# PEER decoder trunk: expert-row gathers read their indices in place in unrolled code, and top-k routing is cut in four parts between dot batches

## What was changed

GpSimd's u-gathers of units 1 to 7 are written out, without the loop, and each takes its index from `idx` itself. The staging copies and their waits are gone; `gather_v` keeps its own. VectorE's dot batches of units 1 to 7 are written out too. `top16` becomes `top8`, one half of it at a call, and `route` has four parts: the first eight of the keys; the second eight and the candidate sums; both halves of the candidates' top 16 and the gate; the index arithmetic. Part u of the routing of unit n + 2 follows batch u of unit n. In unit 0, part 0 of the routing of unit 2 follows batch 1, part 1 follows batch 2, and parts 2 and 3 follow batch 3. The wait for `pickT_done` moves from the routing of unit 5 to that of unit 6. `weigh` at the end of a token tile stays behind the last dot batch.

```diff
@@ GpSimd
-            def gather_u(t, col, batch, half, it=0, stride=0, rows=range(RING)):
-                if rows[0] == 0:
-                    stage_u(t, col, batch, half, it, stride)
-                for r in rows:
-                    pool.wait_ge(slot_free, it * (stride * RING) + batch * RING + r + 1)
-                    pool.sem_inc(gathers_begun, 1)
-                    pool.indirect_dma_start(
-                        out=ring[:, r, :], out_offset=None, in_=peer_u.rearrange("l e d -> (l e) d"),
-                        in_offset=bass.IndirectOffsetOnAxis(ap=idxs[:, half, r:r + 1], axis=0),
-                    ).then_inc(rows_in[r], 16)
-            def stage_u(t, col, batch, half, it, stride):
-                pool.tensor_copy(idxs[:, half, :], idx[:, t, bass.ds(it * (stride * RING) + col, RING)]
-                                 ).then_inc(idx_staged, 1)
-                pool.wait_ge(idx_staged, it * stride + batch // BATCHES * BATCHES + batch + 1)
+            def gather_u(l, row):
+                t, col = divmod(row, PICKS)
+                r = row % RING
+                pool.wait_ge(slot_free, l * JOBS + row + 1)
+                pool.sem_inc(gathers_begun, 1)
+                pool.indirect_dma_start(
+                    out=ring[:, r, :], out_offset=None, in_=peer_u.rearrange("l e d -> (l e) d"),
+                    in_offset=bass.IndirectOffsetOnAxis(ap=idx[:, t, col:col + 1], axis=0),
+                ).then_inc(rows_in[r], 16)
...
-                for n, (j, t) in enumerate(UNITS[1:], 1):
+                for n in range(1, len(UNITS)):
                     unit_routed(n)
-                    with pool.Fori(0, UB // 2) as it:
-                        for half in range(2):
-                            gather_u(t, 2 * TOPK * j + half * RING, b0 + n * UB + half, half, it, 2)
+                    for row in range(n * UB * RING, (n + 1) * UB * RING):
+                        gather_u(l, row)
@@ VectorE
-            def top16(n, vals, out_v, out_i):
-                for half in range(2):
-                    eight = slice(8 * half, 8 * half + 8)
+            def top8(n, vals, out_v, out_i, half):
+                eight = slice(8 * half, 8 * half + 8)
...
-            def route(l, n, heads=range(2)):
+            def route(l, n, heads=range(2), parts=range(4)):
...
-                top16(2 * H, scores.rearrange("p (c k) -> p c k", k=NKEYS), top_, topi_)
...
+                if 0 in parts:
+                    v.wait_ge(rt_moved, len(UNITS) * l + T * j + t + 1)
+                    top8(2 * H, scores, top_, topi_, 0)
+                if 1 in parts:
+                    top8(2 * H, scores, top_, topi_, 1)
...
+                if 2 in parts:
+                    for half in range(2):
+                        top8(H, cand_, best_, pos_[:, 0, :].rearrange("p (h k) -> p h k", h=H), half)
...
+                if 3 not in parts:
+                    return
...
-                if t and j:
+                if n >= PH // 2 + 2:
                     v.wait_ge(pickT_done, T * l + 1)
...
                     dot_batch(0, b * RING, b0 + b)
                     if b == 0:
                         route(l, 1)
-                route(l, 2)
+                    else:
+                        route(l, 2, parts=((0,), (1,), (2, 3))[b - 1])
                 for n, (j, t) in enumerate(UNITS[1:], 1):
-                    with v.Fori(0, UB // 2) as it:
-                        for half in range(2):
-                            dot_batch(t, 2 * TOPK * j + half * RING, b0 + n * UB + half, it, 2)
+                    for u in range(UB):
+                        dot_batch(t, 2 * TOPK * j + u * RING, b0 + n * UB + u)
+                        if n + 2 < len(UNITS):
+                            route(l, n + 2, parts=(u,))
                     if j == PH // 2 - 1:
                         weigh(l, t)
-                    if n + 2 < len(UNITS):
-                        route(l, n + 2)
```

More of the change, by code:

```diff
@@ L482, in gather_v @@
                 pool.tensor_tensor(idxs[:, n % 2, :], picks, picks, ALU.add).then_inc(idx_staged, 1)
-                pool.wait_ge(idx_staged, it * 2 + (2 * l + 1) * BATCHES + t * TB + n + 1)
+                pool.wait_ge(idx_staged, it * 2 + l * BATCHES + t * TB + n + 1)
                 for r in range(RING):
@@ L498, in _ @@
             for l in range(DEPTH):
-                b0 = l * BATCHES
                 def unit_routed(n):
@@ L506, in early @@
                     for row in rows:
-                        b, r = divmod(row, RING)
-                        gather_u(0, b * RING, b0 + b, b % 2, rows=range(r, r + 1))
+                        gather_u(l, row)
                 for i in range(1 if l else 0, len(STREAM[l])):
@@ L1209, in unit_rest @@
                                 oT_hi[at_].bitcast(F32), ALU.subtract).then_inc(ot_rest, 1)
-            def top16(n, vals, out_v, out_i):
-                for half in range(2):
-                    eight = slice(8 * half, 8 * half + 8)
+            def top8(n, vals, out_v, out_i, half):
+                eight = slice(8 * half, 8 * half + 8)
+                for j in range(n):
+                    last = v.max(out_v[:, j, eight], vals[:, j, :])
+                step(last)
+                for j in range(n):
+                    last = v.max_index(out_i[:, j, eight], out_v[:, j, eight], vals[:, j, :])
+                step(last)
+                if half == 0:
                     for j in range(n):
-                        last = v.max(out_v[:, j, eight], vals[:, j, :])
+                        last = v.match_replace(vals[:, j, :], out_v[:, j, eight], vals[:, j, :], LOWEST)
                     step(last)
[L1218 to L1224, removed]
-            def route(l, n, heads=range(2)):
+            def route(l, n, heads=range(2), parts=range(4)):
                 j, t = UNITS[n]
                 H, h0 = len(heads), heads[0]
-                scores = sc[:, j, t, 2 * NKEYS * h0:2 * NKEYS * (h0 + H)]
+                scores = sc[:, j, t, 2 * NKEYS * h0:2 * NKEYS * (h0 + H)].rearrange("p (c k) -> p c k", k=NKEYS)
                 top_, topi_, topf_ = top[:, 0:2 * H], topi[:, 0:2 * H], topf[:, 0:2 * H]
@@ L1234, in route @@
                 hot_, key_ = hot[:, 0:H * TOPK], key[:, :, 0:H * TOPK]
-                v.wait_ge(rt_moved, len(UNITS) * l + T * j + t + 1)
-                top16(2 * H, scores.rearrange("p (c k) -> p c k", k=NKEYS), top_, topi_)
[L1237 to L1243, removed]
-                at_ = slice(TOPK * (2 * j + h0), TOPK * (2 * j + h0 + H))
-                v.tensor_tensor(gate[:, t, at_].rearrange("p (h k) -> p h k", h=H), best_,
-                                best_[:, :, 0:1].broadcast_to([P, H, TOPK]), ALU.subtract).then_inc(gate_sub, 1)
+                at_ = slice(TOPK * (2 * j + h0), TOPK * (2 * j + h0 + H))
+                if 0 in parts:
[3 more added lines that the diff above has]
+                    top8(2 * H, scores, top_, topi_, 1)
+                    v.tensor_copy(topf_, topi_)
+                    halves = top_.rearrange("p (h c) k -> p h c k", c=2)
+                    step(v.tensor_tensor(cand_.rearrange("p h (i j) -> p h i j", j=TOPK),
+                                         halves[:, :, 0, :].unsqueeze(3).broadcast_to([P, H, TOPK, TOPK]),
+                                         halves[:, :, 1, :].unsqueeze(2).broadcast_to([P, H, TOPK, TOPK]), ALU.add))
+                if 2 in parts:
+                    for half in range(2):
+                        top8(H, cand_, best_, pos_[:, 0, :].rearrange("p (h k) -> p h k", h=H), half)
+                    v.tensor_tensor(gate[:, t, at_].rearrange("p (h k) -> p h k", h=H), best_,
+                                    best_[:, :, 0:1].broadcast_to([P, H, TOPK]), ALU.subtract).then_inc(gate_sub, 1)
+                if 3 not in parts:
+                    return
                 v.tensor_scalar(pos_[:, 1, :], pos_[:, 0, :], 4, None, ALU.logical_shift_right)
```

## The program it belongs to

```python
def chunk(xc):                                   # 128 tokens
    q = (xc @ w_q).reshape(T, P_HEADS, 2, P_HALF)
    sc = einsum('thcd,hckd->thck', q, subkeys)
    s_top, i_top = top_k(sc, 16)                 # of 128 keys, both halves
    cand = s_top[:, :, 0, :, None] + s_top[:, :, 1, None, :]
    cand_idx = i_top[:, :, 0, :, None] * 128 + i_top[:, :, 1, None, :]
    best, pos = top_k(cand.reshape(T, P_HEADS, 256), 16)
    e = take_along_axis(cand_idx.reshape(T, P_HEADS, 256), pos).reshape(T, 128)
    g = softmax(best).reshape(T, 128)
    act = gelu(einsum('ted,td->te', u[e], xc))
    return einsum('te,ted->td', g * act, v[e])
```

## Baseline

| what | value |
|---|---|
| median of 3 runs | 3603.18 us (3601.34 to 3604.1) |
| the profiled execution's own time | 3596.89 us |
| its span | 3594.7 us |
| VectorE busy | 2703.1 us (75%) |
| GpSimd busy | 2078.0 us (58%) |
| TensorE busy | 2057.3 us (57%) |
| dots, L1277, both layers | 512, 1186.5 us busy; VectorE idle ahead of them 45.8 us, 29.6 of it for gathered rows |
| u-gather issue on GpSimd, L468, both layers | 512, 964.8 us busy; idle ahead 360.6 us |
| staging copies on GpSimd, L475, 450 to 1200 us | 28, 1225 ns each |
| share of time that the DMA engines are busy, 680 to 690, 690 to 700 and 710 to 720 us | 1.01, 0.46, 1.00 |

### One profiled run, no edit

How to read it: one execution, slowest core, us unless ns; L and a number is a source line. 1 busy time by engine, 2 the same in 40 slices (tenths; PEclk the granted TensorE clock), 3 DMA queues, 4 the chain that set the end, 5 groups by cost and what they waited for, 6 DMA issues and landing times.

```text
span 3594.7 us, 38882 instructions
## 1 busy us (share of the span) xinstructions
PE 2057.3 (57%) x11260; PEld 1846.3 (51%) x11260; DVE 2703.1 (75%) x3790; ACT 939.1 (26%) x2025; POOL 2078.0 (58%) x1446
## 2 busy tenths in 40 slices
PE   7888620013102699997899898510023003799995
PEld 7767520013102588886888777510013003688884
DVE  3754999999999855556466656999999999755556
ACT  3544200049403400000455433100069205300000
POOL 4336877767787444343644356877767786434343
PEclk9999765555555699998899999855555556799997
DMA  6344889999999899998545455889999998899996
GB/s 208 112 135 138 319 313 376 374 366 375 377 403 338 304 373 368 362 384 324 181 148 152 130 169 167 295 356 375 374 364 373 376 396 318 318 371 371 368 383 249
DMA packets 260466, 1094.82 MB, mean 305 GB/s; under 512 B 25728, under 2 KB 26368, under 8 KB 193280
## 3 DMA queue, kind: packets, MB, share of 16 engines
q0 software_dynamic: 147456, 805.37, 57.7%
q1 hardware_dynamic: 110880, 283.15, 23.3%
q10 hardware_dynamic: 2016, 4.93, 0.4%
HBM read 1090.73 MB, written 2.10 MB: 304 GB/s over the span
## 4 chain that ended last, share of the span: by engine, by line
DVE 44%; DMA 21%; PE 15%; issue 9%; POOL 7%; ACT 2%; DVEq 0%; POOLq 0%; SPq 0%; ACTq 0%
DVE ring L1277 23%; DMA vring<-in_peer_v_dram,idxs 18%; DVE ps L1324 6%; PE ps L829 5%; PE ps L830 5%; PE ps L831 5%; POOL ring L468 4%; DMA ring<-in_peer_u_dram,idxs 2%; DVE onehot L1310 2%; ACT prob L634 1%; DVE topi L1219 1%; DVE pos L1219 1%; DVE top L1216 1%; ACT w_hi L563 1%; POOL w_lo L445 1%
## 5 line engine op out<-in xcount | busy, mean ns | idle before, releaser
L1277 DVE CUSTOM_DVE_ANT_0 ring<-ring,xt 128x2048 f32<-128x2048 f32 x512 | 1186.5, 2373 | 45.8 <-DMA ring<-in_peer_u_dram,idxs 29.6
L468 POOL DMA_INDIRECT ring<-in_peer_u_dram,idxs x512 | 964.8, 1884 | 360.6 <-DVE act L1277 180.2
L1324 DVE SCALAR_TENSOR_TENSOR ps<-vring,act,ps 128x1024 f32<-128x1024 f32 x456 | 587.7, 1289 | 414.8 <-DMA vring<-in_peer_v_dram,idxs 406.4
L998 PE MATMUL ps<-spread,vblk 128*128 (+1 forms) x4096 | 887.1, 380 | 1.3 <-ACT spread L710 1.3
L998 PEld LDWEIGHTS ps<-spread,vblk 128*128 128x128 f32 x4096 | 779.9, 190 | 108.4 <-ACT spread L710 1.9
L492 POOL DMA_INDIRECT vring<-in_peer_v_dram,idxs x456 | 435.4, 955 | 612.6 <-DVE ps L1324 521.0
L445 POOL TENSOR_TENSOR w_lo<-raw,w_hi 128x512 fp32r<-128x512 f32 (+1 forms) x264 | 486.4, 1850 | 435.3 <-ACT w_hi L563 415.3
L971 PE MATMUL ps<-ident,pickf 128*128 128x128 f32 x8 | 2.8, 447 | 868.6 <-DVE act L1298 868.6
L983 PE MATMUL ps<-onehot 128*128 128x128 f32 x1024 | 237.2, 425 | 397.6 <-ACT spread L710 267.7
L829 PE MATMUL ps<-xT_hi,w_hi 128*128 128x256 f32 x1312 | 393.4, 300 | 112.3 <-POOL w_lo L445 96.1
L971 PEld LDWEIGHTS ps<-ident,pickf 128*128 128x128 f32 x8 | 1.2, 204 | 869.5 <-DVE act L1298 869.5
(11 more groups left out here) (157 smaller groups left out, 2503.6 us busy)
## 6 DMA issues: line engine op xcount, KB each, us to landing
vblk<-in_peer_v_dram SPq DMA_DIRECT2D x256, 512.0 KB, 6.7
raw<-in_b_w_qkv_dram SPq DMA_DIRECT2D x96, 512.0 KB, 3.8
raw<-in_peer_w_q_dram SPq DMA_DIRECT2D x64, 512.0 KB, 4.6
raw<-in_a_w_qkv_dram SPq DMA_DIRECT2D x40, 512.0 KB, 3.8
raw<-in_a_w_o_dram SPq DMA_DIRECT2D x32, 512.0 KB, 3.9
raw<-in_b_w_o_dram SPq DMA_DIRECT2D x32, 512.0 KB, 4.6
ring<-in_peer_u_dram,idxs POOLq DMA_INDIRECT x512, 9.2
vring<-in_peer_v_dram,idxs POOLq DMA_INDIRECT x456, 6.9
```

What stands on the lines that cost most here:

```text
L468: pool.indirect_dma_start(out=ring[:, r, :], out_offset=None, in_=peer_u.rearrange("l e d -> (l e) d"), in_offset=bass.IndirectOffsetOnAxi ...
L998: last = pe.matmul(ps[:, c // 2, (c % 2) * T * P:(c % 2 + 1) * T * P], vblk[:, r, c * P:(c + 1) * P], spread[:, :, at_, :], start=first an ...
L1277: v.tensor_tensor_reduce(ring[:, r, :], ring[:, r, :], xt[:, t, :], 1.0, 0.0, ALU.mult, ALU.add, act8[:, r:r + 1]).then_inc(slot_free, 1)
L1324: v.scalar_tensor_tensor(out=acc, in0=vslot(j), scalar=act[:, t, bass.ds(it * stride + col + r, 1)], in1=acc, op0=ALU.mult, op1=ALU.add).t ...
```

## Forecast, written ahead of the run

VectorE was taken to set the pace, the DMA engines next. Savings of 4.8, 1.9 and some 5 us sum to 11.7 us a layer, 23 us for two, less 1 us for part boundaries: 3581 us, range 3563 to 3598 us.

## Timing with the edit

New time over old: 0.9851, so faster.

The changed kernel takes 3549.89 us, the median of 4 runs (3545.36 to 3554.01), against 3602.32 us before (3601.34 to 3604.1): the ratio is 0.9851, with a 95% interval from 0.9838 to 0.9864. The direction was right and the size too small: 22 us were foreseen.

What follows compares the result with a forecast made beforehand.

Steps and rivals of the forecast that it cites:

- VectorE sets the pace: Dot stages: VectorE is busy nearly all the time and bounds them, with the DMA engines the next limit.
- Cutting the routing up saves no VectorE time; it can only remove waits: Routing: the same work in either order, about 16 us a unit, so splitting it can gain only from waits.
- A looped batch boundary costs 0.49, a written-out one 0.25 us: Between dot batches, units 1 to 5: writing out 20 batches saves 0.24 us each, 4.8 us a layer.
- 4.8 + 1.9 us: Per layer: 4.8 us from written-out batches of units 1 to 5, 1.9 from waits between routing's last write and first looped dot.
- Units 6 and 7 are held by the DMA: Units 6 and 7: the DMA holds them, so writing out their batches was counted as saving nothing.
- A DMA that no longer pauses shortens units 6 and 7: Units 6 and 7: with GpSimd's copies gone too, shorter row waits; part of some 5 us a layer including unit 0.
- The written-out code may stall: Strongest way to end slower: 56 written-out batches each stalling 1 us would give 3637 us; slower had chance 0.06.
- The mis-sized term: Unit 0's last batch and units 6 and 7: some 5 us a layer of 13.8 us of row waits saved.

## Looking back

### Why the prediction had the right sign and less than half of the size

**What gave the time.** A unit is 32 of a layer's 256 rows; there are eight, 0 to 7. The largest single part is the split of the one routing that now stands between the dot batches of unit 0: two of its parts run at times in which the dots were held, beside GpSimd's subtractions of weights, or waited for a row. With only that one routing put back in one piece, the two dot stages take 17.2 us more and the kernel 3564.4 instead of 3549.9 us. Two more parts are of about the same size. GpSimd's copies of indices are worth 14.4 us with the copies alone put back: unit 7 then takes 8.0 and 6.3 us more, and in unit 0 +2.3 us in layer 0 and -2.2 us in layer 1 cancel. VectorE's loop is worth 12.1 us when only the dots of the kernel before are written out, and 15.6 us where GpSimd's copies are gone already. The routing split of the later units gives 2.6 us. In none of these does VectorE have less arithmetic to do.

**"VectorE sets the pace": right.** With the change, batches of eight dots still take 17.8 us in units 1 to 6, as they did before but for a few last ones of 18.2 to 18.4 us, and nothing of the 49.5 us was given back behind the dots.

**"Cutting the routing up saves no VectorE time; it can only remove waits": wrong, and this is the step that failed.** The prediction looked for held-up time only in the list of waits, where the dots have 13.8 us in layer 0, and took 5 us a layer of it for units 0, 6 and 7; these units gave 15.3 us. (It read the waits as lying in all three; in layer 0, unit 6 has none for rows.) In unit 0 GpSimd still subtracts weights, and a dot that has been issued against such a subtraction stands in the trace as a long dot, not as a wait. The kernel before, GpSimd's and then VectorE's timeline, with the end of batch 2 and the start of batch 3 (start us, us):

```profile
443.99 4.67 POOL L445 TENSOR_TENSOR w_lo<-raw,w_hi 128x1024 fp32r<-128x1024 f32 x2
...
472.68 4.67 POOL L445 TENSOR_TENSOR w_lo<-raw,w_hi 128x1024 fp32r<-128x1024 f32 x2
```

```profile
450.75 2.28 DVE L1277 CUSTOM_DVE_ANT_0 ring<-ring,xt 128x2048 f32<-128x2048 f32 x1
...
470.65 0.17 DVE L1281 COPY act<-act 128x8 f32<-128x8 f32 x1
473.96 5.54 DVE L1277 CUSTOM_DVE_ANT_0 ring<-ring,xt 128x2048 f32<-128x2048 f32 x1 [3.14 <-DMA ring<-in_peer_u_dram,idxs]
479.44 2.28 DVE L1277 CUSTOM_DVE_ANT_0 ring<-ring,xt 128x2048 f32<-128x2048 f32 x1
```

The dot ahead of the one at 450.75 us starts at 443.41 us, behind a copy of `act8` at 443.20 us, and takes 7.42 us where a free one takes 2.29. In the traces of all eight kernels, 122 of the 4096 dots take 4.28 us or more, and every one of them overlaps such a subtraction by 2.1 us or more; no other dot takes over 2.38 us or overlaps one by over 1.4 us. No run took the subtractions away, so that they hold the dots is read from this and not tested. After the change, the same stretch on GpSimd and on VectorE:

```profile
443.31 4.67 POOL L445 TENSOR_TENSOR w_lo<-raw,w_hi 128x1024 fp32r<-128x1024 f32 x2
...
470.77 4.67 POOL L445 TENSOR_TENSOR w_lo<-raw,w_hi 128x1024 fp32r<-128x1024 f32 x2
```

```profile
442.52 0.17 DVE L1274 COPY act<-act 128x8 f32<-128x8 f32 x1
442.60 0.87 DVE L1202 MAX8 top<-sc 128x8 f32<-128x128 f32 x4
443.58 0.28 DVE L1205 FIND_INDEX8 topi<-top,sc 128x8 uint32<-128x128 f32 x1
...
445.85 4.29 DVE L1270 CUSTOM_DVE_ANT_0 ring<-ring,xt 128x2048 f32<-128x2048 f32 x1
450.07 2.28 DVE L1270 CUSTOM_DVE_ANT_0 ring<-ring,xt 128x2048 f32<-128x2048 f32 x1
...
469.98 0.17 DVE L1274 COPY act<-act 128x8 f32<-128x8 f32 x1
...
472.13 3.36 DVE L1227 CAST topf<-topi 128x64 f32<-128x64 uint32 x1
475.42 0.68 DVE L1230 TENSOR_TENSOR cand<-top 128x512 f32<-128x512 f32 x1
476.13 2.29 DVE L1270 CUSTOM_DVE_ANT_0 ring<-ring,xt 128x2048 f32<-128x2048 f32 x1
478.35 2.29 DVE L1270 CUSTOM_DVE_ANT_0 ring<-ring,xt 128x2048 f32<-128x2048 f32 x1
```

The first routing part (3.3 us from the copy to the dot) runs beside GpSimd's subtraction at its usual speed: a FIND_INDEX8 takes 0.28 us, as it does elsewhere. The dot behind it is held for 4.29 instead of 7.42 us, so the second dot starts at the same distance from the batch's end (450.07 - 442.52 = 7.55 us against 450.75 - 443.20 = 7.55 us). Those 3.1 us of routing are free. The second part fills the place of the 3.14 us wait and of a dot that took 5.54 us: from the copy to the second dot it is 478.35 - 469.98 = 8.37 us with the second routing part in it, and was 479.44 - 470.65 = 8.79 us without. Then the other dots of this batch, from the second dot's start to the last one's end, take 16.8 instead of 19.1 us, since they wait less for rows. The Trainium skill, "GPSIMD Engine Reference", section "Key points", says that GpSimd shares its SBUF interfaces with VectorE and contends with VectorE's instructions that have two SBUF inputs or run in a two-port mode. The trace agrees for the dot, which has two SBUF inputs. The cast, which has one, is held too (3.36 us instead of 0.20), and in which mode it ran no view shows; FIND_INDEX8 is not held.

**"A looped batch boundary costs 0.49, a written-out one 0.25 us": right, but the loop cost more than its boundaries.** The boundary at the turn of the loop took 0.7 to 0.8 us, and the piece of routing between two loops 16.4 instead of 15.8 us. With routing in one piece and no copies, writing out VectorE's dots took units 1, 2, 4 and 5 from 89.2 to 89.5 us down to 87.7 to 87.9 us, 1.5 to 1.6 us a unit, where 4.8 + 1.9 us over five units (1.3 us) were forecast. That term was about right. The whole change gave 1.9 us a unit there, 0.2 us of it by the split.

**"Units 6 and 7 are held by the DMA": wrong for unit 6.** There every batch takes 17.8 us after the change, and before it all but one of 18.35 us in layer 1. VectorE sets its pace, and unit 6 gave 1.9 and 2.0 us that were counted as nothing. Without the copies alone it went from 74.0 and 74.2 to 73.5 us, and with the dots written out as well to 72.1 us, so 1.4 us are the loop's.

**"A DMA that no longer pauses shortens units 6 and 7": the pause goes and nothing comes of it; the copies are the cause.** With the change the windows at a routing read as follows (engines' busy us, then TensorE's clock, DMA share, GB/s):

```profile
680.00:690.00 10.00, 0.00 (x0) 0.00 (x0) 10.00 (x9) 0.00 (x0) 6.13 (x4) 0.50 0.82 315
690.00:700.00 10.00, 0.00 (x0) 0.00 (x0) 9.90 (x23) 0.00 (x0) 8.46 (x5) 0.50 1.01 398
```

In the first window the DMA share is 0.82, in the second 1.01. At the routings of units 1 to 5 of layer 0 the share fell to between 0.32 and 0.49 before; now no window of 10 us there is below 0.61. Yet with the routing in one piece unit 7 is 78.2 us against 78.1 and 77.9 us with it in parts. Without the copies, and VectorE's code as before, unit 7 went from 82.2 and 83.5 us to 77.2 and 76.6 us; with the copies put back into the change it is 86.1 and 84.2 us. In unit 7 of the changed kernel GpSimd issues every 2.48 us, one row per dot, while the DMA share is 1.01 to 1.02 (GpSimd's timeline, and a window as above):

```profile
1063.55 2.17 POOL L465 DMA_INDIRECT ring<-in_peer_u_dram,idx  x1 [0.30 <-issue]
1066.03 2.18 POOL L465 DMA_INDIRECT ring<-in_peer_u_dram,idx  x1 [0.30 <-issue]
1060.00:1070.00 10.00, 0.00 (x0) 0.00 (x0) 9.20 (x8) 0.00 (x0) 8.78 (x5) 0.50 1.02 424
```

There is little slack in it. Four copies a unit (1.8 us and a wait of 0.8 each) are some 10 us, and 8.0 and 6.3 us of them come back in the dots' waits; in a window around one copy the DMA share was 0.80. Whether the DMA engines or GpSimd's issues set the pace of unit 7 without the copies, these runs do not separate: both go at one row in 2.48 us. Where VectorE sets the pace there is slack, and with the routing in parts the copies cost nothing: 87.5 us a unit with and without them. With the routing in one piece and the dots written out they cost 0.1 to 1.1 us a unit.

**"The written-out code may stall": it did not.** All 24 batches of units 1 to 6 of each layer take 17.8 us with the code written out.

In the sum, per layer (means of the two): units 1 to 5 were forecast at 6.7 us and gave 9.5; units 0, 6 and 7 were forecast at 5 us and gave 8.4, 2.0 and 4.9, together 15.3 us. The mis-sized term is the last one, in unit 0 above all.

### What to carry to other kernels

A list of waits shows only the engine that stood still. An instruction that is held inside its own duration is as much a gap, so compare the longest of a group with its usual length before saying that an engine has nothing to win. When two engines hold each other, look for work of the waiting engine that the other does not hold, and move it there: 3.1 us a layer of it were free in this kernel for the first routing part alone. Small copies on the feeding engine cost nothing here while the consumer had routing parts between its batches, and over half of their length in the unit where it had nothing between them, so price them by stage. And a part's worth depends on the order in which the parts are taken: VectorE's loop gave 12.1 or 15.6 us.

### What the runs showed of the hardware

- A dot of two 128x2048 SBUF inputs, 2.29 us alone, took 4.3 to 7.4 us beside GpSimd's subtractions; those took 4.67 us a pair beside the routing or one held dot and 7.95 us beside running dots. So either engine's work took longer beside the other's.
- An indirect DMA's issue on GpSimd took 0.94 us while VectorE ran routing or stood, and mostly 1.9 to 2.2 us beside dots (2.83 us right behind a subtraction). In unit 7 the issues keep step with the dots.
- Speeding up VectorE alone made unit 7 of layer 0 longer, 82.2 to 86.4 us, and raised the waits for rows from 13.8 to 20.0 us, with GpSimd's program unchanged.
- Removing the copies from the kernel with the change moved unit 0 by -2.3 us in layer 0 and by +2.2 us in layer 1. With the split, 1.2 us of it in both layers are the cast ahead of the last batch, held for 4.6 us with the copies and for 3.36 without. The other part is the routing of unit 1, behind the first batch. The gap around it is 19.4 us in layer 0 and 23.2 us in layer 1 without the copies, 20.6 and 19.6 us with them, to 0.1 us in every kernel of either kind. In layer 0 the 1.2 us are one cast, held for 1.34 us with the copies and free at 0.20 us without; in layer 1 the change has the copy of `act8` at 2.18 us and the candidate sums at 5.85 us (0.17 and 0.7 us elsewhere), the kernel before only the gate's subtraction at 3.75 us (0.2 us elsewhere). By these durations, which instruction of the routing meets a subtraction of GpSimd's decides it; no run tests that alone.
